# Sums of squares moved behind the second unit, and an inverse root on 128x512

**Trace summary.** The page is one execution under the profiler, slowest core; times in us unless marked ns, Lnnn a source line. Parts: engine busy times, 40 slices in busy tenths (PEclk is TensorE's granted clock), DMA queues, the critical chain, the costliest instruction groups (busy, mean ns, idle before and its releaser), DMA issues.

```text
span 354.4 us, 10162 instructions; the slowest of 8 cores (344.9 to 354.4 us)
## 1 busy us (share of the span) xinstructions
PE 285.2 (80%) x4551; PEld 242.4 (68%) x4551; DVE 176.7 (50%) x508; ACT 86.9 (25%) x179; POOL 0.7 (0%) x8
## 2 busy tenths in 40 slices
PE   0899999979964779479988995778778756699993
PEld 0799888859954755326554595768768756699992
DVE  1443798895695116997375410021255433467005
ACT  4650419870202061513122240100020000001000
POOL 0000000000000000000000000000000000000000
PEclk9999999999999999855558698677677688778887
DMA  7999351499999997295000049999999999600000
GB/s 171 315 323 333 124 179 62 69 143 270 365 291 330 344 331 272 92 332 170 0 0 0 1 140 295 338 334 351 328 305 331 332 315 347 224 4 5 4 4 30
DMA packets 25134, 72.69 MB, mean 205 GB/s; under 512 B 7467, under 2 KB 7851, under 8 KB 24963
## 3 DMA queue, kind: packets, MB, share of 16 engines
q1 hardware_dynamic: 23552, 68.70, 62.2%
q10 hardware_dynamic: 1539, 3.35, 3.2%
HBM read 70.57 MB, written 1.47 MB: 203 GB/s over the span
## 4 chain that ended last, share of the span: by engine, by line
PE 67%; DVE 15%; issue 12%; ACT 4%; DMA 2%; DVEq 0%; SPq 0%; ACTq 0%
PE bank L871 18%; PE bank L616 10%; PE bank L898 6%; PE bank L582 5%; PE bank L583 4%; PE bank L584 4%; PE bank L793 4%; PE bank L600 3%; PE bank L785 3%; PE bank L641 2%; DVE tmpa L922 2%; DVE zc L919 2%; DMA w<-in_wst 2%; PE bank L777 2%; ACT flatk L454 1%
## 5 line engine op out<-in xcount | busy, mean ns | idle before, releaser
L871 PE MATMUL bank<-h,w 128*64 128x66 f32 x1408 | 55.9, 255 | 17.0 <-issue 16.7
L871 PEld LDWEIGHTS bank<-h,w 128*64 128x64 f32 x1408 | 54.2, 169 | 18.5 <-issue 17.9
L582 PE MATMUL bank<-hh,wh 128*128 128x512 f32 x64 | 29.2, 456 | 10.5 <-DVE wl L947 10.5
L583 PE MATMUL bank<-hl,wh 128*128 128x512 f32 x64 | 27.6, 432 | 0.0
L584 PE MATMUL bank<-hh,wl 128*128 128x512 f32 x64 | 27.6, 431 | 0.0
L616 PE MATMUL bank<-hn,w 128*64 128x66 f32 x640 | 21.6, 226 | 6.1 <-issue 6.1
L616 PEld LDWEIGHTS bank<-hn,w 128*64 128x64 f32 x640 | 20.5, 141 | 7.4 <-issue 7.2
L898 PE MATMUL bank<-gg,w 128*64 128x64 f32 x704 | 23.7, 240 | 0.0
L898 PEld LDWEIGHTS bank<-gg,w 128*64 128x64 f32 x704 | 23.6, 155 | 0.0
L785 PEld LDWEIGHTS bank<-diag,prob 88*128 88x128 f32 x96 | 17.7, 272 | 8.6 <-DVE diag L1269 5.2
L785 PE MATMUL bank<-diag,prob 88*128 88x88 f32 x96 | 18.9, 364 | 5.6 <-DVE diag L1269 5.6
(11 more groups left out here) (233 smaller groups left out, 425.5 us busy)
## 6 DMA issues: line engine op xcount, KB each, us to landing
w<-in_wst SPq DMA_DIRECT2D x122, 512.0 KB, 11.9
x<-in_xT SPq DMA_DIRECT2D x4, 512.0 KB, 9.7
uo<-uo_scr SPq DMA_DIRECT2D x8, 159.5 KB, 7.9
u_scr<-uraw ACTq DMA_DIRECT2D x4, 256.0 KB, 3.2
pre<-in_pre ACTq DMA_DIRECT2D x1, 1010.0 KB, 15.1
uc<-u_scr SPq DMA_DIRECT2D x8, 110.0 KB, 5.6
mask<-in_mask ACTq DMA_DIRECT2D x1, 528.0 KB
cst<-in_cst ACTq DMA_DIRECT2D x1, 327.5 KB, 8.3
```

Source lines behind the costliest of these rows:

```text
L582: M.matmul(out, s_hi, m_hi, start=first, stop=False)
L583: M.matmul(out, s_hi, m_lo, start=False, stop=False)
L871: ins = M.matmul(out[cols, 0:NQ], w[:, k, cols], x_[:, NQ * k:NQ * k + NQ], start=(k == 0), stop=(k == KT - 1), skip_group_check=True)
```

**Timings so far.**

- time, median of 2: 355.06 us (354.13 to 355.98)
- profiled execution: 356.37 us, span of its slowest core 354.4 us
- spans of the eight cores: 344.9 to 354.4 us
- PE, PE weight load busy: 285.2 us (80%), 242.4 us (68%)
- DVE, ACT busy: 176.7 us (50%), 86.9 us (25%)
- sums of squares (L600), busy: matmuls 13.6 us, weight loads 15.5 us
- one 512-column matmul of a wide unit (two starts apart), at 36 and at 50 us: 0.43 us, 0.23 us
- one tile's group of squares (eight records), in the chain: 1.50 us
- `rs` ready; high part of unit 5 ready: 43.98 us; 49.83 us
- DMA: 72.69 MB, mean 205 GB/s
- DVE and PE busy from 42 to 60 us: 15.84 and 18.00 of 18.00 us

**Computes.**

```python
def rmsnorm(x, g):
    xf = x.astype(jnp.float32)
    r = xf * lax.rsqrt(jnp.mean(xf * xf, axis=-1, keepdims=True) + EPS)
    return (r * g.astype(jnp.float32)).astype(x.dtype)

h = rmsnorm(x, norm_mix[l])            # x: 512 tokens x 1024 channels
proj = h @ w_in[l]
q, kc, vc, ksl, vsl, kwn, vwn, ng, u, ga, gb = jnp.split(proj, IN_OFFSETS, axis=-1)
```

**Modification.** The squares leave the loop of ScalarE that makes `hh` and come after the high part of unit 1. TensorE sums them behind unit 1 with a 128x128 matrix of ones as stationary operand and 512 columns of squares, so every partition has the sums of all tokens. Units 2 and 3 follow, then small matmuls that turn `rs` into tokens on the partitions, which ScalarE copies to `rsT`, ahead of the first two stores of u. Mean, root, reciprocal and one refinement step are taken on 128x512. `lo(2)` moves ahead of the mean, `hi(2)` ahead of the root, and `growth()`, arithmetic of the state-space layer, between mean and reciprocal. The diagonal matrices and the copy of `rs` out of the bank are gone.

```diff
--- before.py
+++ after.py
@@ -391,19 +391,20 @@
                 A.activation(hh[:, k], x32[:, k], ACT.Copy, scale=lt("gmix")[:, k:k + 1]).then_inc(hh_ok, 1)
                 if k == 1:
                     hi(0)
-                if k >= 4:
-                    a.wait_ge(sq_used, k - 3)
-                A.activation(sq[:, k % 4], x32[:, k], ACT.Square).then_inc(sq_ok, 1)
                 if k == 3:
                     a.dma_start(cst[:, 0:CST["fold"][0]], cst_d[:, 0:CST["fold"][0]]).then_inc(cst_in, 16)
                     a.dma_start(rt[:, 0].bitcast(I32), pos_d).then_inc(pos_in, 16)
                     a.dma_start(pre[:, 3 * NP:], pre_d[:, 3 * NP:PRE["btr"][0]]).then_inc(pre_in, 16)
             hi(1)
+            for k in range(KT):
+                if k >= 4:
+                    a.wait_ge(sq_used, k - 3)
+                A.activation(sq[:, k % 4], x32[:, k], ACT.Square).then_inc(sq_ok, 1)
             a.dma_start(late[:, KT:], late_d[:, KT:]).then_inc(late_in, 16)
             A.activation(xown[:], x32[:, :, Q0:T], ACT.Copy).then_inc(xown_ok, 1)
+            hi(2)
             a.wait_ge(var_ok, 1)
-            A.activation(nrm[:, 0, NQT:2 * NQT], nrm[:, 0, 0:NQT], ACT.Sqrt).then_inc(sd_ok, 1)
-            hi(2)
+            A.activation(nrm[:, 1], nrm[:, 0], ACT.Sqrt).then_inc(sd_ok, 1)
 
             r0, r1 = rt[:, 0], rt[:, 1]
             a.wait_ge(pos_in, 16)
@@ -417,9 +418,11 @@
                 a.dma_start(u_scr[P * i:P * i + P], uraw[:, i]).then_inc(u_put, 16)
 
             hi(3)
-            a.wait_ge(rst_mm, 1)
+            a.wait_ge(rs_ok, 1)
             a.dma_start(mask32[:], mask_d).then_inc(mask_in, 16)
             hi(4)
+            a.wait_ge(rst_mm, 1)
+            A.activation(rsT[:], psum(4)[:, 0:2 * NQT:2], ACT.Copy).then_inc(rst_ok, 1)
             u_store(0)
             u_store(1)
             hi(5)
@@ -592,14 +595,6 @@
                     if n == 0:
                         pe.wait_ge(hl_ok, k + 1)
                     ins = three(psum(n % 4), wh[:, s, k], wl[:, s, k], hh[:, k], hl[:, k], k == 0, k == KT - 1)
-                    if n == 0:
-                        if k == 0:
-                            pe.wait_ge(ones_ok, 1)
-                        pe.wait_ge(sq_ok, k + 1)
-                        for t in range(NQT):
-                            last = M.matmul(psum(4)[:, 2 * t:2 * t + 2], sq[:, k % 4, P * t:P * t + P], ones[:, 0:2],
-                                            start=(k == 0 and t == 0), stop=(k == KT - 1), skip_group_check=True)
-                        last.then_inc(sq_used if k < KT - 1 else ss_ok, 1)
                 ins.then_inc(w_done, 1)
 
             def unit(name):
@@ -704,16 +699,25 @@
             feature(0)
             feature(1)
 
-            pe.wait_ge(rst_ok, NQT)
+            pe.wait_ge(ones_ok, 1)
+            for k in range(KT):
+                pe.wait_ge(sq_ok, k + 1)
+                M.matmul(psum(4), ones[:], sq[:, k % 4], start=(k == 0),
+                         stop=(k == KT - 1)).then_inc(sq_used if k < KT - 1 else ss_ok, 1)
+            feature(2)
+            feature(3)
+            pe.wait_ge(rs_ok, 1)
             for t in range(NQT):
-                ins = M.matmul(psum(4)[:, P * t:P * t + P], ones[:], nrm[:, 1, P * t:P * t + P], start=True, stop=True)
+                ins = M.matmul(psum(4)[:, 2 * t:2 * t + 2], rs[0:1, P * t:P * t + P], ones[0:1, 0:2],
+                               start=True, stop=True)
             ins.then_inc(rst_mm, 1)
-            for n in range(2, 8):
+            for n in range(4, 8):
                 feature(n)
 
             pe.wait_ge(cst_in, 16)
             pe.wait_ge(rs_ok, 1)
             pe.wait_ge(k_out, 1)
+            pe.wait_ge(rst_ok, 1)
             partner(0, krot[:, 0], T)
             for h in range(2):
                 pe.wait_ge(w_lo, WIDE_AT["V1"] + 1)
@@ -1016,20 +1020,18 @@
                 stt(S["gi"], S["e"], 1.0, ALU.add, S["sn"], ALU.mult)
 
             step_size()
+            lo(2)
             v.wait_ge(ss_ok, 1)
-            n_ = [nrm[:, 0, NQT * i:NQT * i + NQT] for i in range(3)]
-            inverse_rms(rsT[:], psum(4)[:, 0:2 * NQT:2], n_[0], n_[1], n_[2], (var_ok, 1), (sd_ok, 1))
-            tt(rsT[:], rsT[:], n_[2], ALU.mult)
-            v.wait_ge(cst_in, 16)
-            for t in range(NQT):
-                V.tensor_scalar(nrm[:, 1, P * t:P * t + P], c("ident"), rsT[:, t:t + 1], None,
-                                ALU.mult).then_inc(rst_ok, 1)
-            lo(2)
+            mean, root = nrm[:, 0], nrm[:, 1]
+            V.tensor_scalar(mean, psum(4), 1.0 / D, EPS, ALU.mult, ALU.add).then_inc(var_ok, 1)
             growth()
-            v.wait_ge(rst_mm, 1)
-            V.tensor_copy(rs[:], psum(4)).then_inc(rs_ok, 1)
+            v.wait_ge(var_ok, 1)
+            v.wait_ge(sd_ok, 1)
+            own.step(V.reciprocal(rs[:], root))
+            tt(root, rs[:], rs[:], ALU.mult)
+            stt(root, root, -0.5, ALU.mult, mean, ALU.mult)
+            V.scalar_tensor_tensor(out=rs[:], in0=root, scalar=1.5, in1=rs[:], op0=ALU.add, op1=ALU.mult).then_inc(rs_ok, 1)
             v.wait_ge(rs_ok, 1)
-
             def channels(i):
                 v.wait_ge(w_done, done(f"U{i}"))
                 V.tensor_tensor(uraw[:, i], psum(i).rearrange("p (c j) -> p j c", j=TC),
```

**Estimate beforehand.** TensorE was taken to limit the first 76 us, with VectorE nearly full behind it. 2.4 us gained at the norm, then 1 to 2.5 lost at unit 5, end +1 to +2.5 less the lighter start's saving: 356.0 us, between 352.0 and 359.5.

**After the run.** The edit cost 1.3% of the run time.

The changed kernel took 360.68 us (median of 11 runs, 358.72 to 364.41), the kernel before 356.21 us on the same chips (median of 10, 353.80 to 357.75). The ratio is 1.0129, 95% interval 1.0080 to 1.0178: 4.5 us more by the medians. The forecast of 356.0 us and its upper bound of 359.5 us are both missed. Some executions of every kernel here have one die at a lower clock; ratios leave those out, and where only a median is given, as for three of the experiments, it may hold some; of the four of the kernel before with ScalarE held, three are of that kind, the profiled one among them.

What follows compares the result with a forecast made beforehand.

Steps and rivals of the forecast that it cites:

- TensorE gets far ahead: Units 0 to 2: without the squares, unit 0 ends near 18 us, unit 1 near 24; TensorE some 11 us ahead.
- The reciprocal on 512 columns holds the norm and unit 3 back: VectorE's norm: reciprocal about 3.3 us, inverse norm at 41.6 us, unit 3's residuals near 44; TensorE idles 7 us.
- Unit 3 ends at 50 to 52 us: TensorE, after idling 7 us for the residuals: unit 3 ends at 50 to 52 us, only then the transposed norm.
- strongest way to a slower result: Unit 3 on TensorE: idle time brings the slower level, 4.8 us more, 362.5 us; slower by over 2% had chance 0.05.
- Two stores of u hold ScalarE for 2.64 us: ScalarE behind the transposed norm: two stores take 2.64 us, so unit 5's high part is ready at 54 to 56 us.
- ScalarE's wait makes unit 5's residuals 1 to 2.5 us late: VectorE at unit 5: residuals start at 54.3 to 56 us instead of 53.28, 1 to 2.5 us lost.
- What follows moves by the same amount, so the end comes 1 to 2.5 us later at most: Behind unit 5: VectorE's full queue feeds everything, so the end moves +1 to +2.5 us, less the lighter start's saving.

**Why the prediction missed: right on the wait, wrong on what follows it.**

The main cause of the 4.5 us: ScalarE waits for the transposed norm ahead of the stores of u and the high part of unit 5, and TensorE makes that norm only behind unit 3. With this wait alone moved behind unit 5, the changed kernel took 358.11 us beside 358.02 us for the kernel before, a ratio of 0.9986 (0.9945 to 1.0027) instead of 1.0129 for the change with the wait where it was.

- **TensorE gets far ahead: right.** The squares left unit 0 and the faster level came at about 17 us instead of 39. The first two units, 0 and 1, ended at 25.3 us on the slowest core (42.1 before), where 24 was forecast. The sums took 7.03 us; about 7 was forecast.
- **The reciprocal on 512 columns holds the norm and unit 3 back: right.** It took 3.35 us (3.3 forecast), the norm was ready at 42.5 us (41.6), the residuals of unit 3 started at 43.6 us (44), and TensorE stood still for 6.78 us (7).
- **Unit 3 ends at 50 to 52 us: too early.** It ended at 53.4 us, because it took 8.5 us in place of 5.5. The granted clock had fallen to 0.50 on every core in the idle time. The prediction had this as its strongest way to a slower result and priced it at 4.8 us for the whole unit; the clock came back after 14 of its 24 matmuls, and it cost 2.8 us on this core and 2.2 us on the mean of the eight. With the idle time filled by matmuls nobody reads, the clock stayed at 1.00, unit 3 took 5.7 us, the residuals of unit 5 came no later than in the kernel before (53.0 against 53.4 us), and the kernel took 358.81 us beside 358.02. The lower clock came on every core, so it belonged in the forecast and not in the exception. The Trainium skill (TensorE: Matmul & The Clock Gate, "What's actually happening") makes the half rate the state of an idle array. By that rule the trace agrees: 0.50 from about 40.7 us on, with TensorE idle since 38.1.
- **Two stores of u hold ScalarE for 2.64 us: misread, and lucky.** In the kernel before that record spans ScalarE's wait for the second channels, which end at 47.50 us; a single store takes 0.33 us there. In the changed kernel both were ready and took 0.83 us. This 1.8 us too much stood against 1.4 us or more too little for the end of unit 3, so the high part of unit 5, forecast for 54 to 56 us, was ready at 56.5 us.
- **ScalarE's wait makes unit 5's residuals 1 to 2.5 us late: right in mechanism, and in its size here.** They were 1.9 us late on the mean of the cores (55.3 against 53.4 us), 3.2 between the two slowest ones. A wait for the end of unit 3, put into the kernel before at the same place, made them 3.3 us late in its profiled execution, and the down projection 5.2 us; its four times, 355.88 to 363.32 us beside 358.02, leave open what it costs in all.
- **What follows moves by the same amount, so the end comes 1 to 2.5 us later at most: this step failed.** The end came 4.5 us later. In the profiled executions unit Q0, the first one for the core's own tokens, started 2.3 us later, but the transposes of the state-space tables behind it 5.5 us and the down projection 5.7 us. The stretch from Q0 to these tables grew from 32.1 to 35.4 us. TensorE stops there at places 128 matmul records apart, for 3.4 us at the longest on the slowest core; in a program 48 records shorter the stops fell so that the cores met 4.5 of them on the mean and not 3.6, 9.1 us together and not 6.8. With 24 small matmuls added to the changed kernel, which bring the number of records back and do nothing else, this stretch took 32.7 us. The stops are a second part of the measured delay up to the tables. How much of the total they carry stays open: with these matmuls the ratio was 1.0111 (1.0073 to 1.0149) against 1.0129 (1.0080 to 1.0178), a gain of anything from nothing to some 3 us.
- **The two parts fit together.** With the wait moved behind unit 5, Q0 starts 2.9 us before that of the kernel before (89.1 against 92.0 us), so the work taken from TensorE is worth something there; the longer stretch behind (35.9 against 32.1 us) takes it back, and the end is where it was. With the residuals of unit 3 computed ahead of the reciprocal instead, it is the same: 36.2 us for the stretch, ratio 0.9985 (0.9949 to 1.0021). That the end would come earlier with a shorter stretch isn't shown: the small matmuls, added to the kernel with the wait moved, brought the stretch to 32.6 us but put Q0 2.5 us later, and it took 356.46 us beside 357.25.
- **The range was too narrow above.** Its upper bound of 359.5 us held the wait but not the stops, and the lower clock had only the exception at 362.5 us, with a chance of 0.05. Of the distance between forecast and result, 1.2 us is also that the kernel before measured 356.21 us beside the changed one and 355.06 us ahead of it.

**What to carry to other kernels.**

An engine that is made faster pays only if what its neighbours wait for comes earlier: follow the first thing that the change makes late (here a four-column transpose behind a whole unit) through the in-order programs of the other engines, and let it wait where its reader needs it. Idle time that a change opens on TensorE also has to be priced at the lower clock for the work behind it, when another engine waits for that work. In a long unrolled program, a few instructions more or fewer move TensorE's recurring stops behind them, so a gain of 2 or 3 us should be looked for stage by stage before it is believed or given up.

**What the runs showed of the hardware.**

- On the slowest core of the changed kernel the granted clock fell from 1.00 to 0.50 with TensorE idle for 2.6 us (idle from 38.1 us; 0.58 on the mean of 40 to 44 us puts the fall at 40.7), and stayed there some 6 us into dense matmuls. With the residuals of unit 3 ahead of the reciprocal, an idle time of 2.23 us, behind 1.05 us of matmuls with two columns, had the same effect: 0.50 from 46.3 us on, back at 49.7. The profile's granted clock reads 1.00 in the first stretch too, where a 512-column matmul takes 0.43 us: there the level is seen from the distance of two starts alone.
- TensorE's stops, 1.86 to 3.37 us on the slowest core of the changed kernel, recur 128 matmul records apart in a stretch in which the queues carry 310 to 344 GB/s, and where they fall depends on the count of records ahead: behind record 107 of the compression with 4,551 records in the program, behind record 27 with 4,503, behind 107 again with small matmuls added. The Trainium skill (Runtime: NRT & Kernel Launch, "Instruction fetch mechanics") says that code is refilled in blocks of 256 instructions and that crossing a block is mostly hidden. The period agrees, as each matmul record goes with one weight load; "hidden" doesn't hold here, where the four stops of the changed kernel's core 1 between Q0 and the tables are 10.95 us together (3.15 + 2.57 + 1.86 + 3.37).
- The DVE reciprocal took 0.18 us on 4 columns and 3.35 us on 512, beside 0.69 us for other fp32 steps on 512 columns.
